# A fifth buffer for weight heads, and expert tokens gathered as head and rest

## Chip, cores, metric

One Trainium2 (trn2) chip, one of its cores. The metric is device time of one execution in microseconds (us); lower is better.

## The reference, cut to what matters

Two residual layers over 256 tokens of width 1024, float32. Each has a token mixer (windowed attention and a gated linear recurrence) and a channel mixer; layer 0's is a dense SwiGLU, layer 1's sends each token to 2 of 8 experts:

```python
for l in range(DEPTH):
    y = hybrid_mixer(x, ...)
    x = layer_norm(DEEPNORM_ALPHA * x + y, ln1_g[l], ln1_b[l])
    if l % 2 == 0: f = swiglu(x, ffn_w_gate[l // 2], ffn_w_up[l // 2], ffn_w_down[l // 2])
    else:          f = moe_swiglu(x, router_w, exp_w_gate, exp_w_up, exp_w_down)  # D_FF_EXPERT = 3584
    x = layer_norm(DEEPNORM_ALPHA * x + f, ln2_g[l], ln2_b[l])
# an expert: (silu(x @ w_gate) * (x @ w_up)) @ w_down, weighted by its share of the softmax over the two chosen
```

## The kernel before, in words

**Three products for one.** TensorE multiplies float32r. A float32 matrix is split into a head (the value rounded by a ScalarE copy to float32r) and a rest (the value less its head, a VectorE subtraction). A product is then head x head + head x rest + rest x head (`three`, lines 1569 to 1573).

**Weights as units.** All weights come as 391 units of 128 x 2048 float32 (1 MiB). Units 0 to 54 are mixers and the dense layer, the other 336 the experts (`UNIT_MOE` = 55). A unit `k` passes these stations:
- SP fetches it into `stage[k % 8]` once unit `k - 8` is used (`fetch_expert`, line 454).
- ScalarE's `split(k)` (line 585) waits for its landing and for unit `k - 4` to be used, and writes `head[k % 4]`.
- VectorE's `split(k)` (line 957) waits for the head and writes `rest` over `stage`.
- TensorE multiplies and counts `unit_used`.

**Experts.** An expert works in 14 chunks of 256 columns of D_FF_EXPERT, three units each: two of gate and up weights, one of down weights. Expert 0 and, of the others ranked by their token counts, the even ones are heavy (up to 128 tokens); the odd ones are light (up to 64). In a light chunk the slots 64 to 127 hold the rests of the 64 tokens, so that two products of the three come from one matmul; `fold` adds the lower half onto the upper (line 1814). A heavy chunk takes 36 matmuls of 512 columns, a light one 24 and the fold. ORDER (lines 71 to 76) writes the order out: 8 heavy chunks, then light and heavy in turn, then 8 light ones.

**The order in a chunk `c`.**
- TensorE (line 2066): turn `hid` of `c`; gate and up of `c + 1` (units `3c+2`, `3c+3`); if due, a scatter, a turning of the selection, slot weights, a gather; down of `c` (unit `3c+4`).
- ScalarE (line 856): split `3c+4`; `hT_heads`; if due, gathered pieces and the scaled output `ye`; split `3c+5`; split `3c+6`; `silu` of `c + 1`, ahead of it `lower_half` in a light chunk.
- VectorE (line 1481): split `3c+4`; `hT_rests`; if due, slot weights, rests of pieces, adding scattered tokens, `ye` rests, selecting; split `3c+5`; split `3c+6`; `hidden` of `c + 1` (the product `hid` = silu(gate) x up, out of PSUM).

**Gathering tokens.** Before a pair of experts starts, its tokens are gathered by matmuls with one-hot columns `sel` (`select`, line 1376). TensorE's `gather` (line 1933) sums head and rest rows of the normalised tokens (`xt_head`, `xt_rest`, split from `xn`) into PSUM, four matmuls a piece, eight pieces of 128 channels a pair. For each piece ScalarE applies the layer norm's gain and bias (`xg_gain`, line 817) into `xg_sum` and takes its head (`xg_heads`, line 823); VectorE takes the rest (`xg_rests`, line 1400, two operations for a pair of experts). Sets 0 and 1 are experts 0 and 1, sets 2 to 4 the pairs 2 and 3, 4 and 5, 6 and 7. GATHER (lines 88 to 93) puts two pieces of a pair's set in each of four chunks. TensorE may start piece `k` once piece `k - 2` was taken out of its bank (line 1955).

**Residual.** POOL makes `xa` = ALPHA x (the normalised tokens with gain and bias) during the first eight expert chunks (line 569 and on); `add_tokens` (line 1435) adds each expert's output to it, from chunk 21 on (SCATTER).

A second pass, for counts over the slots, exists under a condition (`again`); the trace shows one pass.

Of the kernel before, what the change touches and what calls it, by code (L numbers as in the profile page):

```python
# [126 lines left out]
def build(nc, t, out):  # L127
    with ExitStack() as ctx:
# [133 lines left out]
        xg_head = sb("xg_head", [P, 2, KD, 2 * CAP], F32R, at=(arena + 511) // 512 * 512)  # L262
        assert (arena + 511) // 512 * 512 + 2 * KD * 2 * CAP * 4 <= mix_only + 512
# [44 lines left out]
        count_taken, order_ready, tile_gated = sem("count_taken"), sem("order_ready"), sem("tile_gated")  # L308
        scattered, added, returned = sem("scattered"), sem("added"), sem("returned")
# [38 lines left out]
        def piece_cols(s):  # L348

            at = CAP if s == 1 else 0  # L350
            return slice(at, at + len(SETS[s]) * CAP)
# [60 lines left out]

        def down_bank(e):

            return 2 + 2 * (e % 2)
# [11 lines left out]
        def light_count(c):  # L427

            return LIGHT_CHUNKS.index(c) + 1

# [153 lines left out]
        def _(act):  # L584
            def split(k):

                act.wait_ge(landed[k % STAGE_SLOTS], (k // STAGE_SLOTS + 1) * 16)
                if k >= HEAD_SLOTS:
                    act.wait_ge(unit_used, k - HEAD_SLOTS + 1)
                act.activation(head[:, k % HEAD_SLOTS, :], stage[:, k % STAGE_SLOTS, :], ACT.Copy  # L590
                               ).then_inc(head_ready, 1)
# [39 lines left out]
            def silu(used, banks):  # L631
# [13 lines left out]
            def silu_light(used, c):  # L645
# [6 lines left out]
                act.activation(act_sb[0:HALF_CAP, 0, :], ps[0:HALF_CAP, 0, 0:FC], ACT.Silu).then_inc(act_ready, 1)  # L652
# [170 lines left out]
            def xg_heads(again, s, k):  # L823
# [5 lines left out]
                act.activation(xg_head[:, half_of(s), k, piece_cols(s)], xg_sum[:, k, piece_cols(s)], ACT.Copy).then_inc(xg_h, 1)  # L829
# [6 lines left out]
            def experts(again):  # L836
# [5 lines left out]
                if again:  # L842
                    for k in range(KD):
                        xg_gain(again, 0, k)
                        xg_heads(again, 0, k)
# [9 lines left out]
                silu(k0 + 2, 1)  # L855
                for c in range(MOE_CHUNKS):
                    if c < MOE_CHUNKS - 1:
                        split(k0 + 3 * c + 4)
# [15 lines left out]
                    if c < MOE_CHUNKS - 1:  # L874
                        if light(again, c + 1):
                            silu_light(chunk_gated(k0, c + 1), c + 1)
                        else:
                            silu(chunk_gated(k0, c + 1), 1)
# [69 lines left out]
        def _(dve):  # L948
# [8 lines left out]
            def split(k):  # L957
# [3 lines left out]
                                  head[:, k % HEAD_SLOTS, :].bitcast(F32), ALU.subtract).then_inc(rest_ready, 1)  # L961
# [37 lines left out]
            def hidden(g, banks):  # L999

                dve.wait_ge(act_ready, gated_count(g))
                dve.tensor_tensor(hid[:, 0:banks, :], act_sb[:, 0:banks, :], ps[:, 0:banks, FC:2 * FC],  # L1002
                                  ALU.mult).then_inc(hid_ready, 1)
# [8 lines left out]
            def hidden_light(g):  # L1012

                dve.wait_ge(act_ready, gated_count(g))
                dve.tensor_tensor(hid[0:HALF_CAP, 0, :], act_sb[0:HALF_CAP, 0, :], ps[0:HALF_CAP, 0, FC:2 * FC],  # L1015
                                  ALU.mult).then_inc(hid_ready, 1)
# [359 lines left out]
            def select(again, s):  # L1376

                for p in SETS[s]:
                    a = p % 2
                    numbers = half_slots if p in LIGHT and not again else slots  # L1380
                    at = pos_by[:, :, column(p):column(p) + 1] if p else pos[:, :, 0:1]
                    for i in range(TT):
                        last = dve.tensor_scalar(sel[:, i, a * CAP:(a + 1) * CAP], numbers[:, :], at[:, i, :],
                                                 None, ALU.is_equal)
# [15 lines left out]
            def xg_rests(again, s, k):  # L1400
# [4 lines left out]
                for p in SETS[s]:  # L1405
                    a = p % 2
                    whole = slice(a * CAP, (a + 1) * CAP)
                    upper_cols = slice(a * CAP + HALF_CAP, (a + 1) * CAP)
                    lower_cols = slice(a * CAP, a * CAP + HALF_CAP)
                    if p in LIGHT and not again:  # L1410
                        last = dve.tensor_tensor(xg_head[:, half_of(s), k, upper_cols], xg_sum[:, k, lower_cols],
                                                 xg_head[:, half_of(s), k, lower_cols].bitcast(F32), ALU.subtract)
                    else:
                        last = dve.tensor_tensor(xg_rest[:, half_of(s), k, whole], xg_sum[:, k, whole],
                                                 xg_head[:, half_of(s), k, whole].bitcast(F32), ALU.subtract)
# [791 lines left out]
```

## Time and profile before

| | |
|---|---|
| time, median of 3 runs | 1368.46 us (1368.01 to 1369.26) |
| the profiled execution | 1367.28 us, its span 1365.4 us |
| TensorE (PE) busy | 1284.3 us, 94% of the span |
| VectorE (DVE) busy | 1146.5 us, 84% |
| ScalarE (ACT) busy | 979.2 us, 72% |
| mean granted clock | 0.981 |
| DMA | 421.79 MB, mean 309 GB/s over the span |

The span runs from the first instruction to the last. Busy time is that of an engine's own instructions; matmuls overlap in the records, so a busy TensorE may still have room. "DMA share" is the mean busy share of the core's 16 DMA engines. "A <- B" in a row of waits reads: A was idle until B ended. PEld is TensorE's weight load.

### The profile page before, as it was taken

What the parts mean: (1) busy time and instruction counts of PE and PEld (TensorE: products, weight loads), DVE (VectorE), ACT (ScalarE), POOL (GpSimd) and SP (SyncE); (2) the same over time, 40 slices, a digit from 0 to 9 for tenths busy, and PEclk for the clock granted to TensorE, in tenths of its full rate; (3) what the DMA queues carried; (4) which work ended last, traced back from release to release, by engine and by line L of the source; (5) the groups of instructions that cost most, each with busy time, mean ns of one, the idle gap of its engine ahead of it and who ended that gap; (6) DMA issues with size and microseconds to landing.
All of it is one profiled execution on the core that took longest, in us unless ns stands there. A gap on an engine that the chain in (4) does not pass through costs nothing.

```text
span 1365.4 us, 16254 instructions
## 1 busy us (share of the span) xinstructions
PE 1284.3 (94%) x6018; PEld 976.0 (71%) x6018; DVE 1146.5 (84%) x1076; ACT 979.2 (72%) x1020; POOL 66.5 (5%) x49
## 2 busy tenths in 40 slices
PE   9999999999988989899999999999999999999995
PEld 7977888879866867666666676666767666677653
DVE  6786644468879898899999989999998999999986
ACT  5756333356857777887888788788778878877874
POOL 2000500005001010000000000000000000000000
PEclk8998999989999999999999999999999999999998
DMA  9634655545328899999999999999999999999991
GB/s 355 258 139 139 222 186 185 185 154 185 107 79 314 318 382 368 351 369 381 398 392 385 373 353 349 376 405 392 379 382 357 346 378 407 399 374 384 402 381 64
DMA packets 59766, 421.79 MB, mean 309 GB/s; under 512 B 6897, under 2 KB 7057, under 8 KB 9505
## 3 DMA queue, kind: packets, MB, share of 16 engines
q1 hardware_dynamic: 57440, 413.16, 78.6%
q0 software_dynamic: 1856, 7.37, 1.6%
q8 instruction: 51, 0.84, 0.2%
q14 instruction: 35, 0.28, 0.1%
q10 hardware_dynamic: 384, 0.13, 0.0%
HBM read 418.02 MB, written 2.62 MB: 308 GB/s over the span
## 4 chain that ended last, share of the span: by engine, by line
PE 53%; DVE 32%; ACT 11%; issue 5%; POOL 0%; DVEq 0%; ACTq 0%; POOLq 0%
DVE rest L960 25%; PE ps L1571 12%; PE ps L1573 12%; PE ps L1572 12%; ACT head L590 9%; PE ps L1808 4%; PE ps L1810 3%; PE ps L1833 1%; PE ps L1824 1%; DVE hid L1002 1%; DVE hid L1015 1%; PE ps L1664 1%; DVE ye_rest L1423 1%; PE ps L1817 1%; PE ps L1863 1%
## 5 line engine op out<-in xcount | busy, mean ns | idle before, releaser
L960 DVE TENSOR_TENSOR rest<-stage,head 128x2048 fp32r<-128x2048 f32 x391 | 902.2, 2330 | 98.6 <-ACT head L590 96.9
L590 ACT ACTIVATE head<-stage 128x2048 fp32r<-128x2048 f32 x391 | 738.3, 1909 | 46.1 <-PE ps L1573 39.8
L1571 PE MATMUL ps<-head,xg_head 128*128 128x512 f32 x448 | 181.1, 404 | 0.0
L1808 PE MATMUL ps<-head,xg_head 128*128 128x512 f32 x448 | 180.9, 404 | 0.0
L1810 PE MATMUL ps<-rest,xg_head 128*64 128x512 f32 x448 | 175.8, 392 | 0.0
L1573 PE MATMUL ps<-head,xg_rest 128*128 128x512 f32 x448 | 175.1, 391 | 0.0
L1572 PE MATMUL ps<-rest,xg_head 128*128 128x512 f32 x448 | 174.8, 390 | 0.0
L1571 PE MATMUL ps<-head,hT_head 128*128 128x512 f32 x312 | 127.7, 409 | 0.0
L1573 PE MATMUL ps<-head,hT_rest 128*128 128x512 f32 x312 | 122.1, 391 | 0.0
L1572 PE MATMUL ps<-rest,hT_head 128*128 128x512 f32 x312 | 121.9, 391 | 0.0
L1808 PEld LDWEIGHTS ps<-head,xg_head 128*128 128x128 f32 x448 | 84.3, 188 | 38.3
L657 ACT ACTIVATE hT_head<-ps 128x256 fp32r<-128x256 f32 (+1 forms) x67 | 28.1, 419 | 114.8 <-PE ps L1833 114.8
L1571 PE MATMUL ps<-head,xT_head 128*128 128x512 f32 x240 | 96.2, 401 | 1.6 <-DVE xT_rest L1141 1.0
L1571 PEld LDWEIGHTS ps<-head,xg_head 128*128 128x128 f32 x448 | 84.1, 188 | 18.9
L1573 PEld LDWEIGHTS ps<-head,xg_rest 128*128 128x128 f32 x448 | 84.1, 188 | 18.5
L1572 PEld LDWEIGHTS ps<-rest,xg_head 128*128 128x128 f32 x448 | 84.3, 188 | 15.9
L1572 PE MATMUL ps<-rest,xT_head 128*128 128x512 f32 x240 | 94.7, 394 | 0.0
L1573 PE MATMUL ps<-head,xT_rest 128*128 128x512 f32 x240 | 94.6, 394 | 0.0
L1863 PE MATMUL ps<-head,hT_head 128*128 128x512 f32 x224 | 89.0, 397 | 0.7 <-DVE hT_head L1390 0.7
L1865 PE MATMUL ps<-rest,hT_head 128*64 128x512 f32 x224 | 88.7, 396 | 0.0
L1571 PEld LDWEIGHTS ps<-head,hT_head 128*128 128x128 f32 x312 | 58.6, 188 | 23.6 <-issue 12.0
L634 ACT ACTIVATE act_sb<-ps 128x256 f32<-128x256 f32 (+1 forms) x66 | 27.4, 416 | 65.1 <-PE ps L1573 65.0
(268 smaller groups left out, 1658.5 us busy)
## 6 DMA issues: line engine op xcount, KB each, us to landing
stage<-units SPq DMA_DIRECT2D x391, 1024.0 KB, 7.1
ln_rows<-ln_g POOLq DMA_DIRECT2D x4, 512.0 KB, 4.8
ln_rows<-ln_b POOLq DMA_DIRECT2D x4, 512.0 KB, 8.4
rel_bias_by_distance<-rb_rows POOLq DMA_DIRECT2D x1, 1536.0 KB, 10.8
xT_in<-x_channels SPq DMA_DIRECT2D x2, 512.0 KB, 6.6
xa<-x SPq DMA_DIRECT2D x1, 1024.0 KB, 20.7
bias<-rel_bias_by_distance POOLq DMA_DIRECT2D x1, 1024.0 KB, 11.6
out<-xa SPq DMA_DIRECT2D x4, 256.0 KB, 2.0
```

The source lines that it names most:

```text
L590: act.activation(head[:, k % HEAD_SLOTS, :], stage[:, k % STAGE_SLOTS, :], ACT.Copy).then_inc(head_ready, 1)
L634: act.activation(act_sb[:, 0:banks, :], ps[:, 0:banks, 0:FC], ACT.Silu).then_inc(act_ready, 1)
L657: act.activation(turned_head(g)[:, :, 0:banks * P], ps[:, bank, :].rearrange("p (k s) -> p k s", k=2)[:, :, 0:banks * P], ACT.Copy).then_i ...
L960: dve.tensor_tensor(rest[:, k % STAGE_SLOTS, :], stage[:, k % STAGE_SLOTS, :], head[:, k % HEAD_SLOTS, :].bitcast(F32), ALU.subtract).then ...
L1002: dve.tensor_tensor(hid[:, 0:banks, :], act_sb[:, 0:banks, :], ps[:, 0:banks, FC:2 * FC], ALU.mult).then_inc(hid_ready, 1)
L1571: pe.matmul(dst, lhs_head, rhs_head, start=start, stop=False, skip_group_check=True)
L1572: pe.matmul(dst, lhs_head, rhs_rest, start=False, stop=False, skip_group_check=True)
L1573: return pe.matmul(dst, lhs_rest, rhs_head, start=False, stop=stop, skip_group_check=True)
L1808: pe.matmul(ps[:, 0, :], x[:, n, a * CAP:(a + 1) * CAP], wh, start=(n == 0), stop=False, skip_group_check=True)
L1810: last = pe.matmul(ps[0:HALF_CAP, 0, :], x[:, n, a * CAP:a * CAP + HALF_CAP], wr, start=False, stop=False, skip_group_check=True)
L1863: pe.matmul(ps[:, bank + h, :], turned_light(g)[:, f, :], wh, start=(start and f == 0), stop=False, skip_group_check=True)
L1865: last = pe.matmul(ps[0:HALF_CAP, bank + h, :], turned_light(g)[:, f, 0:HALF_CAP], wr, start=False, stop=(stop and f == 1), skip_group_che ...
```

## The change

Five slots for heads from unit 59 on instead of four: `head5` lies apart, and a table says which slot a unit takes and which unit used it last. ScalarE's splits in a chunk move one unit ahead. The rows of `xa` are split once, in chunks 10 to 12, into `xt_head` and `xt_rest`. Sets 2 to 4 are then gathered from them: head rows into columns 0 to 255 of a bank, rest rows into 192 to 447, and ScalarE copies columns 0 to 383 at once (heads of the heavy expert, heads and rests of the light one, rests of the heavy one). Since `xa` holds ALPHA times the tokens, SiLU and the product undo it for experts 2 to 7. `sel` gets 64 columns more.

```diff
+TOKENS = {10: 0, 11: 1}
...
-        xg_head = sb("xg_head", [P, 2, KD, 2 * CAP], F32R, at=(arena + 511) // 512 * 512)
...
+        xg_even = sb("xg_even", [P, KD, 3 * CAP], F32R, at=xg_at)
+        sel = sb("sel", [P, TT, HALF_CAP + 2 * CAP], F32R, at=xg_at + KD * 3 * CAP * 4)
...
-        xg_rest = sb("xg_rest", [P, 2, KD, 2 * CAP], F32R)
-        sel = sb("sel", [P, TT, 2 * CAP], F32R)
+        xg_odd = sb("xg_odd", [P, KD, 3 * CAP], F32R)
+        xg_rest2 = sb("xg_rest2", [P, 2, KD, CAP], F32R, at=place["at"])
+        head5 = sb("head5", [P, UNIT], F32R)
...
+        slots_of, last_user, used_by = [], {i: i - HEAD_SLOTS - 1 for i in range(HEAD_SLOTS + 1)}, []
+        for k in range(N_UNITS + EXPERTS * EXPERT_UNITS):
+            extra = UNIT_MOE + HEAD_SLOTS <= k < N_UNITS
+            slot = min(range(HEAD_SLOTS + extra), key=lambda i: last_user[i])
+            slots_of.append(slot)
+            used_by.append(last_user[slot])
+            last_user[slot] = k
...
             def split(k):
 
                 act.wait_ge(landed[k % STAGE_SLOTS], (k // STAGE_SLOTS + 1) * 16)
-                if k >= HEAD_SLOTS:
-                    act.wait_ge(unit_used, k - HEAD_SLOTS + 1)
-                act.activation(head[:, k % HEAD_SLOTS, :], stage[:, k % STAGE_SLOTS, :], ACT.Copy
+                if used_by[k] >= 0:
+                    act.wait_ge(unit_used, used_by[k] + 1)
+                act.activation(head_of(k), stage[:, k % STAGE_SLOTS, :], ACT.Copy
                                ).then_inc(head_ready, 1)
...
-                act.activation(act_sb[:, 0:banks, :], ps[:, 0:banks, 0:FC], ACT.Silu).then_inc(act_ready, 1)
+                act.activation(act_sb[:, 0:banks, :], ps[:, 0:banks, 0:FC], ACT.Silu, scale=scale).then_inc(act_ready, 1)
...
-                act.activation(xg_head[:, half_of(s), k, piece_cols(s)], xg_sum[:, k, piece_cols(s)], ACT.Copy).then_inc(xg_h, 1)
+                n = HALF_CAP if s else CAP
+                act.activation(xg[0][:, k, s * CAP:s * CAP + n], xg_sum[:, k, s * CAP:s * CAP + n], ACT.Copy
+                               ).then_inc(xg_h, 1)
+
+            def xg_take(again, s, k):
+
+                act.wait_ge(xg_ps, piece_of(again, s, k) + 1)
+                dst, src = xg[half_of(s)][:, k, :], ps[:, piece_bank(s, k), :]
+                if not again:
+                    last = act.activation(dst, src[:, 0:3 * CAP], ACT.Copy)
...
+                last.then_inc(xg_taken, 1)
+
+            def token_heads(i):
+
+                act.wait_ge(xa_ready, 3)
+                act.activation(xt_head[:, i, :], xa[:, i, :], ACT.Copy).then_inc(xtok2_h, 1)
...
                 split(k0 + 2)
                 split(k0 + 3)
+                split(k0 + 4)
...
                 for c in range(MOE_CHUNKS):
                     if c < MOE_CHUNKS - 1:
-                        split(k0 + 3 * c + 4)
+                        split(k0 + 3 * c + 5)
...
                     for s, k in GATHER.get(c - 1, ()):
-                        xg_gain(again, s, k)
-                        xg_heads(again, s, k)
+                        if s > 1 or again:
+                            xg_take(again, s, k)
+                        else:
+                            xg_gain(again, s, k)
+                            xg_heads(again, s, k)
+                    if c in TOKENS and not again:
+                        token_heads(TOKENS[c])
                     if c - 1 in END:
                         ye_heads(again, END.index(c - 1))
-                    if c < MOE_CHUNKS - 1:
-                        split(k0 + 3 * c + 5)
                     if c < MOE_CHUNKS - 2:
                         split(k0 + 3 * c + 6)
+                        split(k0 + 3 * c + 7)
...
+            def gated(dst, silus, ups, scale):
+
+                if scale:
+                    return dve.scalar_tensor_tensor(dst, ups, 1.0 / ALPHA, silus, ALU.mult, ALU.mult)
+                return dve.tensor_tensor(dst, silus, ups, ALU.mult)
...
+                        if few:
+                            last = dve.tensor_scalar(sel[:, i, 0:HALF_CAP], numbers[:, 0:HALF_CAP], at[:, i, :], None,
+                                                     ALU.is_equal)
...
+            def token_rests(i):
+
+                dve.wait_ge(xtok2_h, i + 1)
+                dve.tensor_tensor(xt_rest[:, i, :], xa[:, i, :], xt_head[:, i, :].bitcast(F32), ALU.subtract
+                                  ).then_inc(xtok2_ready, 1)
...
                     for s, k in GATHER.get(c - 1, ()):
-                        xg_rests(again, s, k)
+                        if s == 1 and not again:
+                            xg_rests(again, s, k)
+                    if c - 1 in TOKENS and not again:
+                        token_rests(TOKENS[c - 1])
...
+            def gather_split(again, s, k):
+
+                pe.wait_ge(xtok2_ready, TT)
+                at = 2 * CAP if again else CAP + HALF_CAP
+                upper_cols = PAIR_COLS if again else slice(0, 2 * CAP)
+                for src, to, cols in ((xt_head, 0, PAIR_COLS), (xt_rest, at, upper_cols)):
+                    for i in range(TT):
+                        last = pe.matmul(ps[:, piece_bank(s, k), to:to + 2 * CAP], src[:, i, k * P:(k + 1) * P],
+                                         sel[:, i, cols], start=(i == 0), stop=(i == TT - 1), skip_group_check=True)
+                last.then_inc(xg_ps, 1)
```

## Rows read from the trace of the kernel before

**Rows 1.** Windows: us, busy us by engine (instructions), PEclk, DMA share, GB/s

```profile
651.50:714.60 63.10, 61.21 (x264) 43.78 (x262) 58.71 (x41) 51.82 (x46) 0.00 (x0) 1.00 1.00 398
602.50:651.50 49.00, 47.21 (x203) 34.18 (x203) 46.05 (x36) 38.18 (x34) 0.00 (x0) 1.00 0.98 381
789.90:828.00 38.10, 34.56 (x159) 25.23 (x157) 32.09 (x37) 33.57 (x39) 0.00 (x0) 1.00 0.95 357
523.00:1290.00 767.00, 728.47 (x3174) 525.80 (x3172) 706.66 (x564) 622.56 (x573) 0.00 (x0) 1.00 0.97 378
656.00:672.00 16.00, 15.54 (x68) 11.15 (x67) 14.96 (x11) 13.18 (x12) 0.00 (x0) 1.00 1.01 423
```

**Rows 2.** Tile hid, VectorE, five stretches: duration min/median/max ns, first and last start us

```profile
L1002 DVE TENSOR_TENSOR hid<-act_sb,ps x4: 411/414/419, 602.5 to 651.5; 128x256 f32<-128x256 f32 x4
...
L1002 DVE TENSOR_TENSOR hid<-act_sb,ps x4: 414/416/416, 714.6 to 764.7; 128x256 f32<-128x256 f32 x4
...
L1002 DVE TENSOR_TENSOR hid<-act_sb,ps x5: 412/415/416, 651.5 to 714.6; 128x256 f32<-128x256 f32 x5
...
L1015 DVE TENSOR_TENSOR hid<-act_sb,ps x3: 406/406/411, 789.9 to 828.0; 64x256 f32<-64x256 f32 x3
...
L1015 DVE TENSOR_TENSOR hid<-act_sb,ps x7: 402/406/412, 1298.4 to 1345.7; 64x256 f32<-64x256 f32 x7
```

**Rows 3.** Chain of waits, a quiet pair: start us, us, what

```profile
884.64 1.92 ACT head L590
...
893.61 0.33 DVE hid L1015
...
909.38 0.33 DVE hid L1015
```

**Rows 4.** Waits, quiet pairs, 651 to 715 us: total us, times, longest

```profile
DVE rest L960 <- ACT head L590: 4.4, 11, 0.6
```

**Rows 5.** Timeline of TensorE, 901 to 910 us: start us, us, what [idle before]

```profile
901.54 0.40 PE L1865 MATMUL ps<-rest,hT_head 128*64 128x512 f32 x1
902.19 0.41 PE L1833 MATMUL ps<-ident,hid 128*128 128x128 f32 x2 [0.25 <-DVE hid L1002]
...
909.20 0.39 PE L1573 MATMUL ps<-head,hT_rest 128*128 128x512 f32 x1
909.84 0.31 PE L1824 MATMUL ps<-ident,hid 64*128 64x64 f32 x2 [0.25 <-DVE hid L1015]
```

**Rows 6.** Chain of waits, a gather pair

```profile
810.46 0.46 ACT xg_sum L820
...
812.18 1.91 ACT head L590
```

**Rows 7.** Groups by line and shape: busy us, mean ns | idle before

```profile
L820 ACT ACTIVATE xg_sum<-ps,par 128x256 f32<-128x256 f32 x24 | 13.3, 553 | 0.0
...
L829 ACT ACTIVATE xg_head<-xg_sum 128x256 fp32r<-128x256 f32 x24 | 10.1, 419 | 0.8
L1103 DVE SCALAR_TENSOR_TENSOR xc<-xb,par,xc 128x256 f32<-128x256 f32 x24 | 10.0, 480 | 0.2
...
L1414 DVE TENSOR_TENSOR xg_rest<-xg_sum,xg_head 128x128 fp32r<-128x128 f32 x32 | 9.0, 287 | 1.2 <-ACT xg_head L829 0.9
...
L1411 DVE TENSOR_TENSOR xg_head<-xg_sum,xg_head 128x64 fp32r<-128x64 f32 x32 | 6.8, 219 | 0.8 <-ACT xg_head L829 0.8
...
L691 ACT ACTIVATE pT<-ps 128x384 f32<-128x384 f32 x12 | 5.4, 482 | 2.7 <-PE ps L1655 2.7
...
L1526 DVE TENSOR_TENSOR xT_rest<-xT_in,xT_head 128x1024 fp32r<-128x1024 f32 x2 | 2.4, 1210 | 0.0
...
L897 ACT ACTIVATE xT_head<-xT_in 128x1024 fp32r<-128x1024 f32 x2 | 2.1, 1052 | 1.3 <-DMA xT_in<-x_channels 1.3
```

**Rows 8.** Landing of stage, 651 to 715 us (min/median/max); groups, the head splits

```profile
DMA to landing us min/median/max: 6.5/7.7/9.7
...
L590 ACT ACTIVATE head<-stage 128x2048 fp32r<-128x2048 f32 x391 | 738.3, 1909 | 46.1 <-PE ps L1573 39.8 <-DMA stage<-units 5.8 <-issue 0.4
```

More of the change, by code:

```diff
@@ L629, in xT_gained_only, with silu @@
                                    ).then_inc(xT_gained_act, 1)
-            def silu(used, banks):
+            def silu(used, banks, scale=1.0):
                 act.wait_ge(unit_used, used)
-                act.activation(act_sb[:, 0:banks, :], ps[:, 0:banks, 0:FC], ACT.Silu).then_inc(act_ready, 1)
+                act.activation(act_sb[:, 0:banks, :], ps[:, 0:banks, 0:FC], ACT.Silu, scale=scale).then_inc(act_ready, 1)
             def silu_by_tile(used):
@@ L643, in silu_by_tile, with silu_light @@
                     act.activation(act_sb[:, i, :], ps[:, i, 0:FC], ACT.Silu).then_inc(act_ready, 1)
-            def silu_light(used, c):
+            def silu_light(used, c, scale):
                 act.wait_ge(unit_used, used)
@@ L651, in silu_light @@
                 act.wait_ge(folded, light_count(c))
[L652 removed]
+                act.activation(act_sb[0:HALF_CAP, 0, :], ps[0:HALF_CAP, 0, 0:FC], ACT.Silu,
+                               scale=scale).then_inc(act_ready, 1)
             def hT_heads(g, banks, bank):
@@ L854, in experts @@
                 split(k0 + 3)
-                silu(k0 + 2, 1)
+                split(k0 + 4)
+                silu(k0 + 2, 1, 1.0 / ALPHA if again else 1.0)
                 for c in range(MOE_CHUNKS):
                     if c < MOE_CHUNKS - 1:
-                        split(k0 + 3 * c + 4)
+                        split(k0 + 3 * c + 5)
                     if light(again, c):
@@ L1378, in select @@
                 for p in SETS[s]:
-                    a = p % 2
-                    numbers = half_slots if p in LIGHT and not again else slots
+                    few = p in LIGHT and not again
+                    numbers = half_slots if few else slots
                     at = pos_by[:, :, column(p):column(p) + 1] if p else pos[:, :, 0:1]
                     for i in range(TT):
-                        last = dve.tensor_scalar(sel[:, i, a * CAP:(a + 1) * CAP], numbers[:, :], at[:, i, :],
-                                                 None, ALU.is_equal)
+                        last = dve.tensor_scalar(sel[:, i, sel_cols(p)], numbers[:, :], at[:, i, :], None,
+                                                 ALU.is_equal)
+                        if few:
+                            last = dve.tensor_scalar(sel[:, i, 0:HALF_CAP], numbers[:, 0:HALF_CAP], at[:, i, :], None,
+                                                     ALU.is_equal)
                 last.then_inc(sel_ready, 1)
@@ L1404, in xg_rests @@
                     dve.wait_ge(xg_gained, k // 2 + 1)
[L1405 to L1415, printed above, removed]
+                if s:
+                    last = dve.tensor_tensor(xg[0][:, k, CAP + HALF_CAP:2 * CAP], xg_sum[:, k, CAP:CAP + HALF_CAP],
+                                             xg[0][:, k, CAP:CAP + HALF_CAP].bitcast(F32), ALU.subtract)
+                else:
+                    last = dve.tensor_tensor(xg[0][:, k, RESTS], xg_sum[:, k, 0:CAP], xg[0][:, k, 0:CAP].bitcast(F32),
+                                             ALU.subtract)
                 last.then_inc(xg_ready, 1)
+            def token_rests(i):
+                dve.wait_ge(xtok2_h, i + 1)
+                dve.tensor_tensor(xt_rest[:, i, :], xa[:, i, :], xt_head[:, i, :].bitcast(F32), ALU.subtract
+                                  ).then_inc(xtok2_ready, 1)
             def ye_rests(again, e):
@@ L1468, in experts @@
                     split(k0 + 1)
-                    for k in range(KD):
-                        xg_rests(again, 0, k)
                 else:
@@ L1578, in unit @@
             def unit(k):
-                return head[:, k % HEAD_SLOTS, :], rest[:, k % STAGE_SLOTS, :]
+                return head_of(k), rest[:, k % STAGE_SLOTS, :]
             def to_channels(n):
@@ L2025, in slot_weights @@
                         at = a * EXPERTS
-                        last = pe.matmul(ps[:, 7, at:at + EXPERTS], sel[:, i, a * CAP:(a + 1) * CAP].bitcast(F32),
+                        last = pe.matmul(ps[:, 7, at:at + EXPERTS], sel[:, i, sel_cols(a)].bitcast(F32),
                                          comb_by[:, i, :], start=(i == 0), stop=(i == TT - 1))
@@ L2042, in experts @@
                 for k in range(KD):
-                    if again and k >= 2:
-                        pe.wait_ge(xg_gained_act, gained_act_of(again, 0, k - 2))
-                    elif not again and k >= 6:
+                    if again:
+                        if k >= 2:
+                            pieces_done(again, 0, k - 2)
+                        gather_split(again, 0, k)
+                        continue
+                    if k >= 6:
                         if k % 2:
@@ L2049, in experts @@
                             pe.wait_ge(xg_gained_act, 1)
-                    gather(again, 0, k)
+                    gather(0, k)
                 def x_of(c):
@@ L2055, in x_of @@
                     half, a = e // 2 % 2, e % 2
-                    return (xg_head[:, half, :, :], xg_rest[:, half, :, :], [slice(a * CAP, (a + 1) * CAP)])
+                    rests = xg_rest2[:, half, :, :] if a else xg[half][:, :, RESTS]
+                    return xg[half][:, :, HEADS_OF[a]], rests, [slice(0, CAP)]
                 def first_ready(c):
-                    pe.wait_ge(xg_ready, piece_of(again, 0, c) + 1)
+                    if again:
+                        pieces_done(again, 0, c)
+                    else:
+                        pe.wait_ge(xg_ready, c + 1)
                 for half in range(2):
```

107 lines of the change are left out of this document (68 added, 39 removed).

## The prediction

> **What bounds the kernel now.** First the windows of the expert stage. From 523 to 1290 us VectorE is busy 706.7 of 767 us, ScalarE 622.6, the DMA engines 97%, TensorE's clock granted in full (1.00, the 2.4 GHz level) [rows 1]. Nothing is idle much, so an average names no bound, and I read the stage by its repeating unit, a pair of one light and one heavy chunk (six weight units). The starts of the products `hid` give its length [rows 2]. Quiet pairs, with no other duty: 651.5 to 714.6, four of them, 15.78 us each. Pairs that scatter a finished expert back: 602.5 to 651.5 and 714.6 to 764.7, 16.3 and 16.7 us, 16.5 on average. Pairs that gather the next experts' tokens: 789.9 to 828.0, two of them, 19.05 us. At the end seven light chunks alone, 1298.4 to 1345.7: 7.9 us each. By ORDER, GATHER and SCATTER there are between 523 and 1290 three stretches of two gather pairs, six of three scatter pairs, and some 18 quiet ones.
>
> In a quiet pair the chain goes from TensorE's last gate-up matmul through a ScalarE head split (884.64, 1.92 us) and VectorE's rests to the `hid` product at 893.61, and returns to the same product at 909.38 [rows 3]. So ScalarE is made to split only when TensorE gives a head slot back, and VectorE waits for it: 4.4 us over these four pairs [rows 4]. TensorE has its own gaps. Its matmuls follow each other every 0.23 us. After the one that starts at 901.54 it sits until 902.19, after the one at 909.20 until 909.84, 0.42 and 0.41 us beyond the 0.23 [rows 5]. The floors of a quiet pair are then:
> - TensorE 15.77 - 0.83 = 14.94 us.
> - VectorE 58.7 busy in 63.1 us, a quarter of which is 14.7 [rows 1].
> - ScalarE 51.8 / 4 = 12.95 us [rows 1].
> - DMA: six units are 6.29 MB, 15.8 us at the 398 GB/s of these pairs and 14.9 us at the 423 GB/s of the best 16 us [rows 1]. Its share there is already 1.00.
>
> In a gather pair the chain runs through ScalarE's two operations for each piece (0.46 for the first of them), then its delayed head split at 812.18 (1.91 us), then VectorE [rows 6]. The DMA share falls to 0.95: ScalarE, and VectorE behind it, bound these.
>
> **The change, part by part.**
>
> Pieces of pairs 2 to 4 (24 pieces, 8 in each gather stretch). Removed on ScalarE: 24 x (0.553 + 0.419) = 23.3 us; on VectorE 24 x (0.287 + 0.219) = 12.1 us; added on ScalarE 24 operations of 384 columns from PSUM, for which the nearest row is `pT`, 0.482: 11.6 us [rows 7]. TensorE's work stays: four matmuls of 256 columns a piece before and after. By half of the 0.23 us of 512 columns that is 16 x 0.115 = 1.9 us in a gather pair. Floors of a gather pair afterwards: TensorE 14.94 + 1.9 = 16.8; ScalarE 12.95 + 4 x 0.48 = 14.9; VectorE 14.7. TensorE becomes the bound, and what is late next is its wait for `hid`. I take 17.0, close to the floor because both others have 2 us to spare. Four chunks: 38.1 - 34.0 = 4.1 us, three times: **-12.3**. Ends: 33.6 (all at the floor, -13.5) and 36 (the order of waits keeps half, -6).
>
> Fifth slot. ScalarE now splits one unit further ahead (`3c+5` to `3c+7` where it was `3c+4` to `3c+6`), while VectorE, TensorE and SP keep their order. VectorE then no longer waits for a head; next late is TensorE or the landing. What is behind ScalarE's new waits: in a chunk, `hT_heads` stands behind split `3c+5`, `silu` behind split `3c+7`, and TensorE and VectorE stand behind both. The stage buffer of `3c+7` is freed by unit `3c-1`, and the head slot that this split needs by `3c+2`, three units later, one chunk, 7.9 us on average in quiet pairs. Landing takes 7.7 us median there, 9.7 at most [rows 8]. So the cover is near nothing, where it was one unit (2.6 us) more. A quiet pair thus can't shrink to TensorE's 14.94 unless the landings keep up. Between the DMA's 14.9 and 15.8 I take 15.4: 18 x 0.38 = **-6.8**. Ends: 0 and 18 x 0.84 = -15.1.
>
> Here a rule differs from the row. The Trainium skill (Perfetto Trace Analysis, Roofline) has a single core bounded by its 16 DMA engines at about 435 GB/s, with some 120% of 358, that is 430, as the practical ceiling. By this estimate six units take 14.6 us, the DMA would cap nothing, and the sum would be that of the third rival. The trace shows 398 GB/s at a share of 1.00 over 63 us and 423 for 16 us, so only short stretches come near it.
>
> Scatter pairs. TensorE's floor is 14.94 + 4 x 0.23 = 15.9 (two 512-column matmuls a chunk more); the DMA runs at 0.98 and 381 GB/s [rows 1]. From 16.5 I take 16.1: 18 x 0.4 = **-7.2**; ends 0 and -11. Light tail: ScalarE and VectorE take turns there too; from 7.9 to 7.5 a chunk, six times: **-2.4**; ends 0 and -3.
>
> Split residual rows. Two ScalarE copies of 1024 columns (1.05 each) and two VectorE subtractions (1.21 each) in chunks 10 to 12 [rows 7]. They read `xa` after POOL's last step and before the first scatter at chunk 21. Nothing hides them on VectorE: **+2.3**; ends +0.5 and +4.5 (both engines in turn).
>
> Selection columns. Two VectorE operations of 64 columns more for each of four sets; nearest row 0.219 [rows 7], of which some 0.04 overlaps: **+1.4**; ends 0 and 1.8.
>
> Scale by 1/ALPHA. SiLU with a scale: no row shows it for these shapes; I take 0, since only a constant changes, with 84 x 0.1 = 8 us of ScalarE time, mostly covered, as the other end. The product `hid` for 84 chunks becomes a scalar_tensor_tensor: 0.480 in the nearest row against 0.415 [rows 7, 2]. That is 0.065 x 84 = 5.5 us of VectorE, which stands in front of TensorE's turn. I take 0 beyond the pair lengths above, which are set by TensorE and DMA; ends 0 and +5.5. Smaller heads of the second expert, and the fewer selected columns: 0.
>
> Sum: -12.3 - 6.8 - 7.2 - 2.4 + 2.3 + 1.4 = -25.0. The profiled execution took 1367.28 us (span 1365.4), so 1342.3 on its scale; the median of the runs is 1.18 above it: 1368.46 - 25.0 = **1343.5 us**.
>
> **The rivals.**
> A is the above. With its ends used half on the fast side and a third on the slow, 1335 to 1353.
> B, the fifth slot gives nothing: the DMA is already at its rate. For it: share 1.00 in quiet pairs, 0.98 in scatter pairs. Against: windows at 423 exist, and ScalarE's idle time before a split is TensorE's (39.8 us) far more than the DMA's (5.8) [rows 8]. Left are -12.3 + 3.7 and some 2 us of the slower products: 1362.
> C, all pairs go to TensorE's floor: gather -13.5, quiet -15.1, scatter 18 x 0.6 = -10.8, tail -3, plus 3.7: 1330. For it: VectorE 14.7 and ScalarE 12.95 have room. Against: three engines would have to mesh at 98% each, on a DMA at 420 GB/s throughout.
> D, slower: ScalarE now stands at a landing with `silu` behind it. Its place is the split `3c+7`, its price the lateness, paid in each of the some 98 chunks from 12 on. Gather and additions alone leave -8.6; so it decides from 0.09 us a chunk. Landings of up to 9.7 us against a chunk of 7.9 speak for it. With 0.2 us a chunk: 1368.5 - 8.6 + 19.6 = 1379.5. Against it: a slower chunk relieves the DMA, and in the trace before ScalarE's waits for landings of `stage` come to 5.8 us in all 391 splits [rows 8].
>
> **How the numbers follow.** A 0.61, B 0.18, C 0.14, D 0.07. The prediction is A's 1343.5. The range 1330 to 1360 holds A, most of C's and about half of B's. About 0.2%, 2.7 us, is what a measurement can tell from no change: faster 0.90 (A, B, C but a few of B's worst), same 0.03, slower 0.07.
>
> **What would show it.** Right: `hid` to `hid` over a gather stretch near 34 us; quiet pairs near 15.4 with VectorE's wait for ScalarE's head gone and waits of ScalarE on the DMA of `stage` in its place; one 384-column operation a piece near 0.48 us; gather pairs bounded by TensorE. Wrong: quiet pairs at 15.8 with the DMA at 1.00 (B), at 15.0 with 415 GB/s and more (C), above 15.8 with ScalarE idle before a landing and `silu` late (D); or gather pairs above 18 us.

## The result, and the profile after

The changed kernel takes 1321.34 us, median of 4 runs (1319.26 to 1324.99), against 1368.24 us for the kernel before beside it (4 runs). The ratio is 0.9659, with a 95% interval of 0.9637 to 0.9682. That is 46.9 us less. The forecast was 25 us less, 1343.5, and the measured time lies below its range of 1330 to 1360. The profiled execution took 1320.72 us, with a span of 1318.9.

The page of the changed kernel: the busy shares, and the chain that ended last.

```profile
PE 1272.7 (96%) x6018; PEld 975.9 (74%) x6018; DVE 1137.3 (86%) x1038; ACT 967.0 (73%) x998; POOL 66.5 (5%) x49
...
PE 80%; DVE 8%; ACT 6%; DMA 4%; issue 2%; POOL 0%; SPq 0%; POOLq 0%; ACTq 0%; DVEq 0%
```

Now 80% of the chain lies on TensorE. The same stretches as in [rows 1], cut again at the starts of the same `hid` products. They are the four quiet pairs, three scatter pairs, three more scatter pairs, the two gather pairs, and chunks 12 to 104. The columns are the window, its length, then each engine's busy time in the order PE, PEld, DVE, ACT, POOL, the granted clock, the DMA share and GB/s.

```profile
640.40:700.80 60.40, 60.40 (x264) 44.04 (x262) 58.31 (x41) 51.33 (x46) 0.00 (x0) 1.00 1.01 417
594.10:640.40 46.30, 46.21 (x201) 33.70 (x200) 45.86 (x35) 38.07 (x34) 0.00 (x0) 1.00 1.00 403
700.80:748.80 48.00, 47.22 (x207) 34.57 (x205) 47.19 (x37) 39.81 (x36) 0.00 (x0) 1.00 1.00 398
773.40:806.70 33.30, 32.91 (x155) 24.74 (x154) 29.39 (x20) 28.58 (x31) 0.00 (x0) 1.00 0.98 372
520.00:1246.60 726.60, 719.82 (x3171) 528.10 (x3170) 696.32 (x523) 608.39 (x549) 0.00 (x0) 1.00 1.00 399
```

The quiet pairs are the plainest reading: 60.40 us for four, so 15.1 each (15.78 before), and TensorE busy for all 60.40 of them. The DMA engines draw 417 GB/s at a share of 1.01. Before, they drew 398 at a share of 1.00. So that share had not meant that they could give no more.

Inside one such pair the chain of waits holds TensorE instructions alone, where before it went through ScalarE's head split and VectorE's rests [rows 3]. The shares by line, and one of its 0.23 us matmuls with the fold behind it:

```profile
by line: PE ps L1646 18.5%; PE ps L1648 17.6%; PE ps L1647 16.1%; PE ps L1940 11.0%; PE ps L1883 10.9%; PE ps L1885 10.8%; PE ps L1938 10.7%; PE ps L1892 2.2%; PE ps L1908 1.9%; PE ps L1899 1.6%
...
661.91 0.23 PE ps L1648
662.15 0.38 PE ps L1892
```

The waits over the whole span (us in total, times, longest), of the kernel before and of the changed one. VectorE's wait for a head falls from 96.9 us to 27.4, and in the quiet pairs (640 to 701) no row of it is left, where [rows 4] had one:

```profile
DVE rest L960 <- ACT head L590: 96.9, 147, 1.6
```

```profile
DVE rest L1024 <- ACT head L624: 27.4, 27, 1.4
...
ACT head L624 <- DMA stage<-units: 15.5, 24, 3.8
```

The new and the moved operations, by form: the product with the factor, the one 384-column operation for a piece (two rows, `xg_odd` and `xg_even`), the two token splits, and the wider selection.

```profile
L1079 DVE SCALAR_TENSOR_TENSOR hid<-ps,act_sb 128x256 f32<-128x256 f32 x42 | 17.6, 419 | 6.7 <-ACT act_sb L668 6.4
L873 ACT ACTIVATE xg_odd<-ps 128x384 fp32r<-128x384 f32 x16 | 6.9, 486 | 0.0
L1080 DVE TENSOR_TENSOR hid<-act_sb,ps 128x256 f32<-128x256 f32 x14 | 5.8, 414 | 1.0 <-ACT act_sb L668 0.9
L873 ACT ACTIVATE xg_even<-ps 128x384 fp32r<-128x384 f32 x8 | 3.4, 485 | 0.0
L1489 DVE TENSOR_TENSOR xt_rest<-xa,xt_head 128x1024 fp32r<-128x1024 f32 x2 | 2.4, 1211 | 0.0
L888 ACT ACTIVATE xt_head<-xa 128x1024 fp32r<-128x1024 f32 x2 | 2.1, 1063 | 0.0
L1456 DVE TENSOR_SCALAR sel<-half_slots,pos_by 128x64 fp32r<-128x64 f32 x8 | 2.0, 246 | 0.0
```

A ledger from the starts of the same `hid` products in both traces says where the 46.5 us of the span went:

| stretch | before | after | difference | forecast |
|---|---|---|---|---|
| start to chunk 12 | 522.3 | 520.0 | -2.3 | about 0 |
| three gather stretches, each | 38.1 | 33.3 | 3 x -4.8 = -14.4 | -12.3 |
| six scatter stretches, the first two | 49.0, 50.1 | 46.3, 48.0 | -14.2 for all six | -7.2 |
| three quiet stretches of four pairs, the first | 63.1 | 60.4 | -7.6 for the three | -6.8, for 18 pairs |
| chunks 98 to 104 (three pairs) | 47.7 | 46.1 | -1.6 | in the -6.8 |
| the rest between 12 and 104 (selection, first steps, three quiet pairs) | | | -2.6 | +3.7 for tokens and selection; its quiet pairs in the -6.8 |
| light tail from 104 | 56.4 | 53.7 | -2.7 | -2.4 |
| after the last `hid` | | | -1.1 | 0 |

### The profile page after: what moved, and what is told of

Same layout as the page of the kernel before. It is cut to its first block, busy times and chain, and to the rows that moved or that the text cites. A ratio compares the mean times of both kernels' runs of the same rounds, so it can differ in the third digit from the quotient of the medians.

```text
span 1318.9 us, 16197 instructions
## 1 busy us (share of the span) xinstructions
PE 1272.7 (96%) x6018; PEld 975.9 (74%) x6018; DVE 1137.3 (86%) x1038; ACT 967.0 (73%) x998; POOL 66.5 (5%) x49
## 4 chain that ended last, share of the span: by engine, by line
PE 80%; DVE 8%; ACT 6%; DMA 4%; issue 2%; POOL 0%; SPq 0%; POOLq 0%; ACTq 0%; DVEq 0%
PE ps L1646 18%; PE ps L1648 16%; PE ps L1647 16%; PE ps L1883 6%; PE ps L1885 6%; DVE rest L1024 4%; PE ps L1938 3%; ACT head L624 3%; PE ps L1940 3%; DMA stage<-units 2%; PE ps L1892 2%; PE ps L1908 1%; PE ps L1899 1%; DMA rel_bias_by_distance<-rb_rows 1%; DMA bias<-rel_bias_by_distance 1%
## 5 line engine op out<-in xcount | busy, mean ns | idle before, releaser
L1024 DVE TENSOR_TENSOR rest<-stage,head 128x2048 fp32r<-128x2048 f32 x391 | 898.3, 2323 | 27.6 <-ACT head L624 27.4
L1648 PE MATMUL ps<-head,hT_rest 128*128 128x512 f32 x312 | 121.9, 391 | 0.0
L1648 PE MATMUL ps<-head,xT_rest 128*128 128x512 f32 x240 | 94.2, 392 | 0.0
L1646 PE MATMUL ps<-head,xg_odd 128*128 128x512 f32 x224 | 90.8, 405 | 0.0
L1883 PE MATMUL ps<-head,xg_odd 128*128 128x512 f32 x224 | 90.5, 404 | 0.0
L1646 PE MATMUL ps<-head,xg_even 128*128 128x512 f32 x224 | 90.4, 404 | 0.0
L1883 PE MATMUL ps<-head,xg_even 128*128 128x512 f32 x224 | 90.4, 403 | 0.0
L1885 PE MATMUL ps<-rest,xg_odd 128*64 128x512 f32 x224 | 88.0, 393 | 0.0
L1885 PE MATMUL ps<-rest,xg_even 128*64 128x512 f32 x224 | 87.9, 392 | 0.0
L1648 PE MATMUL ps<-head,xg_odd 128*128 128x512 f32 x224 | 87.6, 391 | 0.0
L1648 PE MATMUL ps<-head,xg_even 128*128 128x512 f32 x224 | 87.5, 391 | 0.0
L1647 PE MATMUL ps<-rest,xg_even 128*128 128x512 f32 x224 | 87.3, 390 | 0.0
L1647 PE MATMUL ps<-rest,xg_odd 128*128 128x512 f32 x224 | 87.2, 389 | 0.0
L668 ACT ACTIVATE act_sb<-ps 128x256 f32<-128x256 f32 (+1 forms) x66 | 27.5, 416 | 67.9 <-PE ps L1648 67.9
```

Of the source, the lines that this page charges most:

```text
L1024: dve.tensor_tensor(rest[:, k % STAGE_SLOTS, :], stage[:, k % STAGE_SLOTS, :], head_of(k).bitcast(F32), ALU.subtract).then_inc(rest_ready, 1)
L1646: pe.matmul(dst, lhs_head, rhs_head, start=start, stop=False, skip_group_check=True)
L1647: pe.matmul(dst, lhs_head, rhs_rest, start=False, stop=False, skip_group_check=True)
L1648: return pe.matmul(dst, lhs_rest, rhs_head, start=False, stop=stop, skip_group_check=True)
L1883: pe.matmul(ps[:, 0, :], x[:, n, a * CAP:(a + 1) * CAP], wh, start=(n == 0), stop=False, skip_group_check=True)
L1885: last = pe.matmul(ps[0:HALF_CAP, 0, :], x[:, n, a * CAP:a * CAP + HALF_CAP], wr, start=False, stop=False, skip_group_check=True)
```

## The experiments

The theory after the result: ScalarE's lead of one unit lets VectorE run without waiting, and TensorE then sets the pace at its own 14.9 to 15.1 us a pair; the DMA engines can feed that. The rivals: the lighter pieces brought most of it; the slot by itself, without the new order, is enough; the DMA or VectorE stands just below, so that no more was to be had. Ten kernels were run, the last three of them once each.

**The slot and the order alone.** The kernel before, with the fifth slot laid in the odd halves of `xg_rest` that its light experts leave unused, and with ScalarE's splits in the new order. Gathering is that of before.

```diff
+        head5 = xg_rest[:, :, :, CAP:2 * CAP].rearrange("p h k c -> p (h k) c")
...
-                if k >= HEAD_SLOTS:
-                    act.wait_ge(unit_used, k - HEAD_SLOTS + 1)
+                if used_by[k] >= 0:
+                    act.wait_ge(unit_used, used_by[k] + 1)
...
-                        split(k0 + 3 * c + 4)
+                        split(k0 + 3 * c + 5)
...
-                    if c < MOE_CHUNKS - 1:
-                        split(k0 + 3 * c + 5)
                     if c < MOE_CHUNKS - 2:
                         split(k0 + 3 * c + 6)
+                        split(k0 + 3 * c + 7)
```

> The kernel before with the fifth slot and the order of ScalarE's splits that goes with it; gathering as before. Theory 1 (the slot frees VectorE and ScalarE, TensorE alone then sets the pair, and the DMA can carry 418 GB/s): quiet pairs 15.05 us, scatter pairs near 15.95, gather pairs about 17.3 (ScalarE has 16.8 us of work in one, as much as TensorE), in all 1326 to 1332 us. Rival 2 (the gain comes from the lighter pieces and what follows from them, the slot gives nothing): quiet pairs 15.8, in all above 1360 us.

Measured: 1323.23 us against 1367.55, ratio 0.968 (0.9664 to 0.9696). So these lines by themselves are worth 44 us, and the whole change 47. The time lies 3 us below the 1326 to 1332 that I had expected. Its windows, a quiet stretch and a gather stretch:

```profile
640.20:700.60 60.40, 60.40 (x263) 44.03 (x262) 58.27 (x40) 51.51 (x46) 0.00 (x0) 1.00 1.00 417
773.00:807.90 34.90, 32.97 (x155) 24.76 (x155) 32.31 (x36) 32.17 (x39) 0.00 (x0) 1.00 0.99 374
```

The quiet stretch is as long as in the full change. The gather stretch went from 38.1 to 34.9, with the old pieces. That is two thirds of the 4.8 us that the whole change gains there, and I had put all of it down to lighter pieces. Cut at the same `hid` starts as the ledger, slot and order alone give -9.5 us in the three gather stretches, -14.5 in the six scatter stretches, -7.5 in the three quiet ones, -1.6 from chunk 98 to 104, -4.2 in the rest between 12 and 104, -3.0 before chunk 12, -2.7 in the light tail and -1.2 after it, 44.3 us of the span in all (the single numbers are rounded).

**The pieces alone.** The changed kernel with four slots and the old order of splits.

```diff
-            extra = UNIT_MOE + HEAD_SLOTS <= k < N_UNITS
+            extra = 0
...
-                split(k0 + 4)
...
-                        split(k0 + 3 * c + 5)
+                        split(k0 + 3 * c + 4)
...
+                    if c < MOE_CHUNKS - 1:
+                        split(k0 + 3 * c + 5)
                     if c < MOE_CHUNKS - 2:
                         split(k0 + 3 * c + 6)
-                        split(k0 + 3 * c + 7)
```

> The changed kernel with four head slots and ScalarE's splits in the old order; rows gathered already split. Theory 1: quiet pairs 15.8 as before, gather pairs 17 to 17.5, in all 1355 to 1362 us. Rival 2: quiet pairs under 15.4, in all under 1345 us.

Measured: 1361.41 us, ratio 0.9953 (0.9936 to 0.9969), 6 us less than before. The windows, quiet and gather:

```profile
653.00:716.20 63.20, 61.25 (x264) 43.73 (x262) 58.77 (x41) 51.95 (x46) 0.00 (x0) 1.00 0.99 397
791.80:826.30 34.50, 34.09 (x159) 25.35 (x157) 29.52 (x21) 29.82 (x31) 0.00 (x0) 1.00 0.97 367
```

Here the gather stretch became 3.6 us shorter, 10.8 for the three of them (34.5 each), and the quiet pairs did not. Chunk 14 came some 5 us later than before (544.6 against 539.5), which is what tokens and selection cost with no slot beside them. The gains do not add in full. In a gather stretch they are 3.2 us by the slot, 3.6 by the pieces and 4.8 by both, since TensorE then bounds it: busy 32.91 of 33.30. In the totals, 44 and 6 apart and 47 together, the difference is no larger than the intervals.

**The slot without the order.** The changed kernel with its five slots, and ScalarE's splits at the old places (the last hunks of the diff above, not its first).

> The changed kernel with five slots, but ScalarE's splits at their old places (3c+4, 3c+5, 3c+6). Theory 1a (the slot is what counts: the head slot of a split is free one unit earlier, so ScalarE need not wait for TensorE in either order): quiet pairs 15.1 to 15.3, in all 1322 to 1332 us. Rival 1b (the lead of one unit over VectorE is what counts): VectorE waits for heads as before, quiet pairs above 15.5, in all above 1340 us.

Measured: 1358.17 us, ratio 0.9927 (0.991 to 0.9943). A slot that ScalarE does not use a unit earlier gives some 3 us beside the pieces (1361.41 without it). The quiet stretch, and VectorE's wait for heads in the whole span:

```profile
649.60:712.60 63.00, 60.50 (x264) 44.05 (x263) 58.52 (x42) 51.30 (x46) 0.00 (x0) 1.00 0.99 394
```
```profile
DVE rest L1024 <- ACT head L624: 93.5, 127, 1.6
```

Its chain of waits in a pair is still that of the kernel before: `silu` (`act_sb`), then a head split, then VectorE's rests. First that of the kernel before, with the row of `silu` that stands ahead of the split of [rows 3], then that of this run:

```profile
884.36 0.02 ACT act_sb L634
884.38 0.26 issue
884.64 1.92 ACT head L590
886.56 0.02 issue
886.58 2.29 DVE rest L960
```

```profile
664.28 0.02 ACT act_sb L668
664.31 0.26 issue
664.57 1.92 ACT head L624
666.48 0.02 issue
666.51 2.29 DVE rest L1024
```

So what stood in the way was not only the count of slots. In the old order the split stands behind `silu`, which waits for TensorE (`ACT act_sb L668 <- PE ps L1648`, 7.2 us in the quiet stretch), and VectorE has no split head in hand meanwhile.

**The order without the slot.** The changed kernel with `extra = 0` alone.

> The changed kernel with four head slots, but ScalarE's splits in the new order (3c+5 to 3c+7). Theory 1 (the lead of one unit counts, and it needs the slot): the split 3c+7 must now wait for both gate-up units of the chunk and stands ahead of silu, so silu comes 1.9 us later in each chunk: pairs of 17 us and more, in all above 1400 us. Rival 1c (the order alone gives the lead, the slot is not needed): under 1340 us.

Measured: 1427.82 us, ratio 1.0437 (1.042 to 1.0454). The quiet stretch, then ScalarE's wait:

```profile
665.00:735.70 70.70, 61.52 (x262) 43.73 (x262) 59.06 (x41) 52.40 (x47) 0.00 (x0) 1.00 0.97 355
```
```profile
ACT head L624 <- PE ps L1648: 173.2, 160, 3.9
```

A pair takes 17.7 us on average. ScalarE stands at a split for a slot that TensorE has not given back, with `silu` behind it. That is the mechanism of my rival D, with a slot where D had a landing. Slot and order need each other. Beside the pieces, and against 1361.41 with neither, the slot alone is worth some 3 us, the order alone costs 66, and both together save 40.

**The factor in the product.** The changed kernel with `hid` as the plain product everywhere. Left out is the factor 1/ALPHA on the up half for experts 2 to 7; SiLU keeps its scale.

```diff
-                if scale:
+                if False:
```

> The changed kernel with the product hid as a plain tensor_tensor for all experts; the factor 1/ALPHA of that product is left out. If TensorE sets every pair, the cheaper product (0.415 for 0.480 us) gives nothing: 1320 to 1322.5 us. If VectorE's product still stands on the path in front of TensorE's turn, 84 x 0.065 = 5.5 us are given back: 1316 us.

Measured: 1320.01 us, ratio 0.9664 (0.9639 to 0.9689), no different from the change. One product takes 419 ns with the factor and 414 ns without (the groups above). The row with 480 ns [rows 7], from which my upper end of 5.5 us came, has a scalar for each partition, which this one has not.

**Seven stage buffers.** In the changed kernel and in the one before, to see how much cover the landings had in each.

```diff
-STAGE_SLOTS, HEAD_SLOTS = 8, 4
+STAGE_SLOTS, HEAD_SLOTS = 7, 4
```

> The changed kernel with seven stage buffers instead of eight, so that every fetch is issued one unit (2.5 us) later. Theory 1: the changed kernel has less than 1 us of cover for a landing, so most of the 2.5 us a round of units is lost: a pair needs (landing 7.2 us and the path behind it), quiet pairs 16 to 17 us, in all 1360 to 1420 us. Rival 3 (landings are covered well, the DMA isn't near the path): within 5 us of the changed kernel, 1321 to 1326 us.

> The kernel before with seven stage buffers. Theory 1: its splits come 3 us and more after their landings, so one unit less of lead costs it little: quiet pairs 15.8 to 16.0, in all 1368 to 1378 us. Rival 4 (the kernel before was already held by its DMA): above 1385 us.

Measured: the changed kernel goes to 1412.74 us, ratio 1.0338 (1.0319 to 1.0358). The one before stays at 1368.05 (10 runs), ratio 1.0001 (0.9988 to 1.0014). The changed kernel with seven, the quiet stretch and ScalarE's wait for landings:

```profile
657.60:729.30 71.70, 65.12 (x264) 46.78 (x262) 58.75 (x40) 52.88 (x46) 0.00 (x0) 0.93 0.92 353
```
```profile
ACT head L624 <- DMA stage<-units: 115.4, 141, 3.8
```

So my reading of the cover was right, a whole unit of it is used up by ScalarE's lead, and the conclusion from it was not. With eight buffers lateness is hardly paid: 15.5 us of such waits in the whole span. One buffer fewer, and rival D happens in full, at 17.9 us a pair on average, where I had expected 16 to 17. Single pairs took between 15.5 and 20.3 us. The granted clock was 0.93 there too, after TensorE's idle waits, so a part of the 17.9 is the clock's. TensorE was busy 65.12 us for 264 matmuls that took 60.40 in the change, so by my estimate that part is at most 4.7 of the 11.3 us by which the stretch grew.

**The token split twice.** The head copies and rest subtractions of the two `xa` rows done a second time, into tiles not yet in use.

```diff
+                act.activation(xt_rest[:, i, :], xa[:, i, :], ACT.Copy)
                 act.activation(xt_head[:, i, :], xa[:, i, :], ACT.Copy).then_inc(xtok2_h, 1)
...
+                dve.tensor_tensor(xg_odd[:, 4 * i:4 * i + 4, 0:2 * CAP], xa[:, i, :].rearrange("p (k s) -> p k s", k=4),
+                                  xt_head[:, i, :].bitcast(F32).rearrange("p (k s) -> p k s", k=4), ALU.subtract)
```

> The changed kernel with the two head copies and the two rest subtractions of the 1024-column rows done twice (each once more, into tiles that are free then). Theory 1: VectorE has no room in chunks 10 to 14, so its 2 x 1.2 us come out in full there: 2 to 2.5 us later at chunk 14, and in all 1323 to 1324 us. Rival 5 (hidden beside TensorE): under 0.7 us later at chunk 14.

Measured, in one run: 1325.79 us. Chunks 8 to 14 took 53.1 us (the `hid` starts 487.8 and 540.9) against 50.4 in the change: 2.7 us for one more split of the tokens, where I had 2.3. The whole is 1.8 us above the 1324 that I had expected at most; the change's own runs spread over 1319.26 to 1324.99, so this total says little. A second split shows what VectorE can't hide when it is full, not what the first one cost. For that there is the kernel with slot and order alone, which has neither tokens nor the wider selection:

```profile
L1040 DVE TENSOR_TENSOR hid<-act_sb,ps x4: 402/407/411, 486.2 to 535.3; 64x256 f32<-64x256 f32 x4
```
```profile
L1080 DVE TENSOR_TENSOR hid<-act_sb,ps x7: 402/412/421, 486.9 to 537.3; 64x256 f32<-64x256 f32 x4, 128x256 f32<-128x256 f32 x3
```

Chunks 8 to 14 take 49.1 us there and 50.4 in the change. So the first split, with the first of the wider selections, cost some 1.3 us.

**Less for TensorE.** Is TensorE really the bound, and what stands below it? In the heavy gate-up one of the three products, the rest of the tokens by the head of the weights, is left out: 8 matmuls of a pair.

```diff
-                        last = three(ps[:, i, :], x_head[:, c, tok], x_rest[:, c, tok], wh, wr, c == 0, c == KD - 1)
+                        if k < UNIT_MOE:
+                            last = three(ps[:, i, :], x_head[:, c, tok], x_rest[:, c, tok], wh, wr, c == 0, c == KD - 1)
+                        else:
+                            pe.matmul(ps[:, i, :], x_head[:, c, tok], wh, start=(c == 0), stop=False,
+                                      skip_group_check=True)
+                            last = pe.matmul(ps[:, i, :], x_head[:, c, tok], wr, start=False, stop=(c == KD - 1),
+                                             skip_group_check=True)
```

> The changed kernel without the rest-of-x by head-of-weight matmuls in the gate-up units of heavy experts: 8 of 60 matmuls of a pair are left out, 1.8 us of TensorE, whose floor falls to 13.2. Theory 1 (at 15.05 us a quiet pair TensorE is the bound and VectorE with 14.6 and the DMA with 417 GB/s stand just behind): quiet pairs 14.7 to 15.0 us. Rival 6 (only TensorE is near its bound): quiet pairs under 14.3.

Measured, in one run: 1295.94 us. The quiet stretch:

```profile
638.00:695.70 57.70, 54.02 (x230) 37.71 (x230) 57.70 (x42) 50.45 (x45) 0.00 (x0) 1.00 1.01 424
```

The 8 matmuls would have been 1.84 us of TensorE at 0.23. A pair lost 0.7, to 14.4, between what either side expected. Now VectorE is busy 57.70 of 57.70. So TensorE was the bound, and VectorE stands 0.7 us behind it.

This stretch does not show what the DMA can keep up. Six units in 14.4 us are 437 GB/s, and it moved 424, so part of what was used had landed before. The second quiet stretch took 59.3 us, 14.8 a pair, and ScalarE waits for landings there (4.4 us, 12 times):

```profile
850.40:909.70 59.30, 54.20 (x230) 37.72 (x230) 57.87 (x42) 51.85 (x46) 0.00 (x0) 1.00 1.01 417
```

**Less for TensorE and VectorE.** The same, and VectorE's rests of the expert units over three quarters of their columns. The last quarter's rest is left out, and TensorE reads the third quarter's again. What remains is ScalarE and the DMA.

```diff
+                n = UNIT if k < UNIT_MOE else 3 * UNIT // 4
+                dve.tensor_tensor(rest[:, k % STAGE_SLOTS, 0:n], stage[:, k % STAGE_SLOTS, 0:n],
+                                  head_of(k)[:, 0:n].bitcast(F32), ALU.subtract).then_inc(rest_ready, 1)
```

> The kernel of pe_less with VectorE's rests over three quarters of each unit's columns only (TensorE reads the third quarter again in place of the fourth): VectorE falls by 3.2 us a pair to 11.4, ScalarE stays at 12.9. What is left as a bound is the DMA. If it carries at most what the changed kernel draws, 417 GB/s: quiet pairs 15.05. If packets of 8 KB at their usual time are the limit: 14.8 to 14.9 us, 425 GB/s. If it has more room: ScalarE's 13 to 14 us.

Measured, in one run: 1266.23 us. From 700 to 1200 us, and ScalarE's waits for landings in the whole span:

```profile
700.00:1200.00 500.00, 471.21 (x2060) 337.53 (x2058) 407.97 (x384) 446.78 (x402) 0.00 (x0) 1.00 1.01 425
```
```profile
ACT head L624 <- DMA stage<-units: 48.5, 106, 3.1
```

The DMA gives 425 GB/s over 500 us, and no compute engine is busy more than 94%. Six units, 6.29 MB, take 14.8 us at that rate, the second of the three cases that I had written down. VectorE has 2.9 us less to do in a pair than in the run before it, and the quiet pairs are no shorter: 58.8 to 59.4 us for four. The cap that I had put at 15.4 us a pair, 408 GB/s, was not there. These two runs point to one at 14.8, some 0.3 us below the 15.1 of the change, so the DMA stands closer behind TensorE than VectorE does. Whether these transfers could be made faster by other means wasn't tried.

None of the kernels that compute the whole reference beat the change.

## Why the prediction missed, point by point

**The step that failed: what the fifth slot is worth.** The sum gave it -6.8 us for the quiet pairs, -7.2 for the scatter pairs and -2.4 for the light tail, and nothing in the gather stretches, before chunk 12 and in the stretches between. Slot and order by themselves took 44 us. By the ledger the change gained 21.5 us more than the sum: 7.0 in the scatter pairs, 5.2 in the rest between 12 and 104, 3.5 in the 15 quiet pairs that the ledger names (-9.2 for -5.7), 2.3 before chunk 12, 2.1 in the gather stretches, 1.4 from chunk 104 to the end. What the slot removes was named rightly: VectorE's wait for heads fell from 96.9 to 27.4 us and left the quiet pairs. But I read from [rows 3] that a split waits only for a slot. It also stood behind `silu`, and the slot without the order left a pair at 15.75 us.

**The DMA's cap on the quiet pairs.** I put these between TensorE's floor of 14.94 and 15.78 and chose 15.4, because the DMA share was 1.00 at 398 GB/s and only 16 us showed 423. They came to 15.1, at 417 GB/s. The slot alone shows the same 60.40, and with less for the other engines the DMA gave 425 for 500 us. At a share of 1.00 the engines had still been able to move more, so the share was no sign of the limit. ScalarE's waits for landings, 5.8 us in 391 splits [rows 8], which I had used only against rival B, spoke against this cap as well: the engine that takes the landings hardly waited for them. In the quiet pairs of the change it doesn't wait for one, where I had named such waits as a sign of being right. The Trainium skill (Perfetto Trace Analysis, Roofline) treats about 120% of 358 GB/s as the practical ceiling of a single core, by my estimate 430; the trace agrees, with 425.

**Scatter pairs: a floor set too high, and the same caution.** I put TensorE's floor at 15.9 and took 16.1. The two stretches that I had read came to 15.4 and 16.0 a pair, the six to -14.2 us where I had -7.2. The first of them lies below my floor, with TensorE busy 46.21 of 46.30 us, so the floor was lower. I had counted four more matmuls into every pair, 12 for three pairs. A stretch of three pairs has 8, four of each of two lines, since only four of its six chunks scatter. In the change, the first of the two lines in the first stretch:

```profile
L2065 PE MATMUL ps<-ye_head,selT x4: 387/388/389, 598.6 to 624.3; 128*128 128x512 f32 x4
```

With 8 my floor would have been 14.94 + 8 x 0.23 / 3 = 15.55, and the six stretches came to 15.7 a pair on average.

**Gather pairs: the size near, the cause half wrong.** 33.3 where I had 34.0, and TensorE is the bound, as forecast. But I gave the whole gain to the lighter pieces. The slot by itself gives 3.2 of the 4.8 us, the pieces by themselves 3.6. So the near number is partly luck. One 384-column operation takes 485 to 486 ns, for which I had taken 482.

**The additions.** Tokens and selection: +3.7 forecast. They cost some 1.3 us in chunks 8 to 14, and 0.2 in each of the stretches from 41 to 44 and from 69 to 72, where the later sets are selected (24.6 against 24.4 with slot and order alone), so some 1.7 in all from chunk 8 on. A second split of the tokens cost 2.7. So "nothing hides them" was too strong for the first one. The selection's 64-column operation takes 246 ns, where I had the row of 219. SiLU's scale and the product's factor at 0: the product shows 5 ns more, and without it the time is the same. SiLU's scale by itself wasn't tried. The stretches that hold these costs still came out 2.6 us shorter in sum, with three quiet pairs among them, and the start to chunk 12 gave another 2.3 that I had not counted at all; with slot and order alone these are 4.2 and 3.0. The light tail, -2.7, was near the -2.4.

**The rivals.** B, the slot gives nothing, fell with the first experiment. C, all pairs at TensorE's floor, was the right mechanism, and I had argued against it that three engines would have to mesh at 98%. TensorE ran at 100% and VectorE at 97% of a quiet stretch. C's own number, 1330, was still 9 us too slow, by the scatter floor, the start and the stretches between. It gave the quiet pairs more than they gave, 0.84 us each for the 0.61 measured over 15 of them, so 1330 was near in part by errors that offset each other. D, slower, did not happen, but stood one stage buffer away (+91 us with seven), and in the same form with a slot in place of a landing (+106 us without the fifth slot).

## What to carry to other kernels

Read a DMA share together with its reader's waits. Here the engine that takes the landings hardly waited for them, so the transfers followed the compute, although their share was 1.00, and the faster kernel drew more, 417 GB/s for 398. There was not much more to draw: 425. A buffer more is worth what the order of the engine that fills it makes of it, so slot and order are one change and are costed as one. Two cures of the same wait add up only in part (3.2 and 3.6 us gave 4.8), and a deeper lead eats the cover of the stage before it: price that by taking one buffer away.

## What had not been expected of the hardware

- The DMA engines moved 425 GB/s over 500 us, at a share of 1.01, in 1 MB transfers. At 398 GB/s the share was 1.00 already.
- A product with a constant factor, read from PSUM, took VectorE 419 ns for 256 columns against 414 ns for the plain one.
- In the kernel with seven stage buffers the granted clock was 0.93 in the quiet stretch. TensorE had been stopping there, with four waits of its weight load for ScalarE (`lower_half`), 8.3 us in all, up to 3.1 us long.
